# VectorE's position steps moved behind the first chunk's activation, x's first square shared between two engines, later transposes of x inside a block, and a 288-byte gap in SBUF

## What was changed

There are four parts, all within one kernel.

1. On VectorE the position steps are split in three. The integer split and its conversion to float stay at the start, with the low halves of blocks 6 and 7 now between and behind them. The distances, `near` and the mask move behind the activation of chunk 0, with the low halves of blocks 9, 10 and 11 between them. The low halves up to block 17 now stand ahead of the first one-hot step of the bias.
2. The square sum of x's first tile goes from ScalarE to VectorE; ScalarE keeps that of the second tile and the root. The counts that later squares wait for are smaller by one.
3. The second transposes of x ahead of the second FFN stood between its first and second block; they now stand in the middle of the second.
4. An unused tensor of 72 floats (288 bytes) per partition is allocated, which moves what is allocated after it.

```diff
@@ -102,6 +102,7 @@
 GATE_BANK = {name: 4 + n % 3 for n, name in enumerate(GATES)}
 MK_BANK = (6, 7, 6, 7, 6, 7, 6, 7)
 GAIN_MEM = 4
+GAP = 72
...
@@ -165,6 +166,7 @@
         bias, vm, ahead_bias, ahead_values = overlay(
             [("bias", [P, HEADS, KEYS + 1], F32)], [("vm", [P, MT, D], F32), ("ahead_bias", [P, 2, BLOCK], F32)],
             [("ahead_values", [P, 2, BLOCK], F32)])
+        sb("gap", [P, GAP])
         (sil, act, actT, begin, hot, inrange, rep,
          qtok, att, qT, pt, xqT, kz, vv, cv, ktok, gc, rbc, cuw, cuv, ahead_pad, ahead_weights, ahead) = overlay(
             [("sil", [P, 2, 2, FC], F32), ("act", [P, 2, 2, FC], F32), ("actT", [P, 2, 2, 2 * FC], F32R),
...
@@ -212,7 +214,7 @@
         tab_high = sem("tab_high")
 
         rooted, rstd_made = sem("rooted"), sem("rstd_made")
-        squared = sem("squared")
+        squared, halo_squared = sem("squared"), sem("halo_squared")
         qscale_made = sem("qscale_made")
         diag_made, rbc_mm, rbc_made = sem("diag_made"), sem("rbc_mm"), sem("rbc_made")
         h_high, h_low = sem("h_high"), sem("h_low")
...
@@ -457,7 +459,7 @@
             def both(src, kt, cols):
                 return [src[:, part, kt, cols] for part in range(2)]
 
-            def rows(step, blocks, outs, tokens, source, norm=None):
+            def rows(step, blocks, outs, tokens, source, norm=None, in_the_middle=None):
 
                 for b in blocks:
                     n = FIRST[step] + b
...
@@ -472,6 +474,8 @@
                         for o, cols in zip(outs, tokens):
                             ins = three(o, both(source, kt, cols), parts(n, k * HALF, (k + 1) * HALF),
                                         kt == 0, kt == DT - 1)
+                        if k == 0 and in_the_middle:
+                            in_the_middle()
                     ins.then_inc(block_done, 1)
 
             def columns(n, o, source, cols):
...
@@ -491,7 +495,7 @@
                     ins = pe.matmul(o[:, 0:CONV_TOK], w_low, hT[:, 0, kt, conv_tokens], start=False, stop=kt == DT - 1)
                 ins.then_inc(block_done, 1)
 
-            def gate_up(f, c, after_first_block):
+            def gate_up(f, c, in_second_block):
                 tiles = tiles_of(f)
                 if f == 0 and c >= 2:
                     pe.wait_ge(act_made, per_tile(f, c - 1 - (c == 2), 1))
...
@@ -499,9 +503,8 @@
                     pe.wait_ge(act_made, per_tile(f, c - 2, 0))
                 for b in range(4):
                     rows(("gu", f, c), (b,), [gu_bank(f, c, i) for i in range(len(tiles))],
-                         [tok(t) for t in tiles], hT, norm=3 * f if c == 0 else None)
-                    if b == 0:
-                        after_first_block()
+                         [tok(t) for t in tiles], hT, norm=3 * f if c == 0 else None,
+                         in_the_middle=in_second_block if b == 1 else None)
 
             def turn_act(f, c):
                 tiles = tiles_of(f)
...
@@ -577,9 +580,9 @@
                     pe.wait_ge(mk_made, j - 1)
                 columns(FIRST[("mk", j)], bank[MK_BANK[j]][:, 0:M], memhT, slice(0, M))
 
-            def ffn(f, after_first_block=lambda: None):
+            def ffn(f, in_second_block=None):
                 for c in range(CHUNKS):
-                    gate_up(f, c, after_first_block if c == 0 else lambda: None)
+                    gate_up(f, c, in_second_block if c == 0 else None)
                     if c == 0 and f == 0:
                         pe.wait_ge(made_consts, 3)
                     if c >= 1:
...
@@ -873,7 +876,11 @@
             emitted = HALVED
             keep(RAW)
             e.wait_ge(x_in, 16)
-            square_root((0, 1), 0, xs, 0)
+            e.activation(junk[:, :], xs[:, 1, :], ACT.Square, accum_out=ss[:, 1:2]).then_inc(squared, 1)
+            e.wait_ge(squared, 1)
+            e.wait_ge(halo_squared, 1)
+            e.wait_ge(eps_made, 1)
+            e.activation(rstd[:, 0, 0:2], ss[:, 0:2], ACT.Sqrt, bias=epst[:, 0:1], scale=1.0 / D).then_inc(rooted, 1)
 
             def ffn(f):
                 tiles = tiles_of(f)
...
@@ -1158,43 +1165,53 @@
             emitted = HALVED
             keep(SPLIT)
 
-            def look_at_positions():
-
-
-                steps = 0
-
-                def step(*made):
-
-                    nonlocal steps
-                    for ins in made:
-                        ins.then_inc(pos_step, 1)
-                    steps += len(made)
-                    e.wait_ge(pos_step, steps)
+            steps = 0
+
+            def step(*made):
+
+                nonlocal steps
+                for ins in made:
+                    ins.then_inc(pos_step, 1)
+                steps += len(made)
+                e.wait_ge(pos_step, steps)
+
+            def split_positions():
 
                 e.wait_ge(pos_in, 16)
                 step(e.tensor_scalar(ihigh[:, :], ipos[:, :], 16, None, ALU.arith_shift_right),
                      e.tensor_scalar(ilow[:, :], ipos[:, :], POS_HIGH - 1, None, ALU.bitwise_and))
+                keep(SPLIT + 1)
                 step(e.tensor_copy(fhigh[:, :], ihigh[:, :]), e.tensor_copy(flow[:, :], ilow[:, :]))
-                for d, f in ((dhigh, fhigh), (dlow, flow)):
+                keep(SPLIT + 2)
+
+            def square_halo():
+                e.wait_ge(x_in, 16)
+                e.scalar_tensor_tensor(out=sil[:, :, :, :].rearrange("p a b n -> p (a b n)"), in0=xs[:, 0, :], scalar=1.0,
+                                       in1=xs[:, 0, :], op0=ALU.mult, op1=ALU.mult, accum_out=ss[:, 0:1]
+                                       ).then_inc(halo_squared, 1)
+                reciprocal(0, (0, 1), 1)
+                keep(SPLIT + 3)
+
+            def distances():
+
+                for n, (d, f) in enumerate(((dhigh, fhigh), (dlow, flow))):
                     step(*[e.tensor_scalar(d[:, tok(t)], f[:, 0:P], f[:, 3 * P + 1 + t:3 * P + 2 + t], 1.0,
                                            ALU.subtract, ALU.mult) for t in range(2)],
                          e.tensor_scalar(d[:, KEYS:], f[:, P:3 * P], f[:, 3 * P:3 * P + 1], -1.0,
                                          ALU.subtract, ALU.mult))
-                keep(SPLIT + 1)
+                    keep(SPLIT + 4 + n)
                 step(e.tensor_scalar(wrap[:, :], dhigh[:, :], -0.5 * POS_HIGH, float(POS_HIGH), ALU.is_lt, ALU.mult))
                 step(e.tensor_tensor(dhigh[:, :], dhigh[:, :], wrap[:, :], ALU.add))
                 step(e.scalar_tensor_tensor(out=dhigh[:, :], in0=dhigh[:, :], scalar=float(POS_HIGH), in1=dlow[:, :],
                                             op0=ALU.mult, op1=ALU.add))
                 e.tensor_scalar(near[:, :], dhigh[:, 0:KEYS], -1.0, float(WINDOW), ALU.max, ALU.min
                                 ).then_inc(rel_made, 1)
-                keep(SPLIT + 2)
-                reciprocal(0, (0, 1), 1)
+                keep(SPLIT + 6)
 
                 step(e.tensor_scalar(wrap[:, KEYS:], dhigh[:, KEYS:], float(WINDOW), 1.0, ALU.is_lt, ALU.mult))
                 step(e.scalar_tensor_tensor(out=wrap[:, 0:KEYS], in0=dhigh[:, KEYS:], scalar=0.0, in1=wrap[:, KEYS:],
                                             op0=ALU.is_ge, op1=ALU.mult))
                 step(e.tensor_scalar(mask[:, :], wrap[:, 0:KEYS], -1.0, MASKED, ALU.add, ALU.mult))
-                keep(SPLIT + 3)
 
             def one_hot(r):
...
@@ -1256,6 +1273,8 @@
                         e.scalar_tensor_tensor(out=act[:, c % 2, i, :], in0=gu_bank(f, c, i)[:, FC:],
                                                scalar=rstd[:, 3 if f else 0, t:t + 1], in1=sil[:, c % 2, i, :],
                                                op0=ALU.mult, op1=ALU.mult).then_inc(act_made, 1)
+                    if f == 0 and c == 0:
+                        distances()
                     if c >= 1:
                         actT_low_of(c - 1)
                     if f == 0 and 3 <= c < 3 + BIAS_ROUNDS:
...
@@ -1268,13 +1287,16 @@
                               memx[:, :, :].rearrange("p a m -> p (a m)"),
                               memhT[:, 0, :, :].rearrange("p a m -> p (a m)")).then_inc(memh_low, 1)
                     if f == 0 and 2 <= c < 2 + BIAS_ROUNDS:
+                        if c == 2:
+                            keep(END[("down", f, 0)] + SPLIT - 2)
                         one_hot(c - 2)
                 keep(END[("down", f, CHUNKS - 3)] + SPLIT - 2)
                 if f == 0:
                     bias_evac(BIAS_ROUNDS - 1, 1)
                 actT_low_of(CHUNKS - 1)
 
-            look_at_positions()
+            split_positions()
+            square_halo()
             e.wait_ge(made_consts, 3)
             e.wait_ge(x_in, 16)
             ffn(0)
```

More of the change, by code:

```diff
@@ L896, in ffn @@
                         e.wait_ge(mem_in, 32)
-                        square_root((0, 1), 4, memtok, 2)
+                        square_root((0, 1), 4, memtok, 1)
                     if f == 0 and c == MEM_AT + 2:
```

(12 more changed lines are left out.)

## What the kernel has to compute

```python
x = x + 0.5 * swiglu_ffn(rms_norm(x, ffn1_norm[l]), ffn1_w_gu[l], ffn1_w_down[l])
h = rms_norm(x, mix_norm[l])
q, k, v, c_pre, b_post, u, g_attn, g_conv = split_cols(h @ w_in[l], IN_WIDTHS)
attn = sliding_window_gqa(q, k, v, positions, rel_bias, sinks[l])   # window 128, T5 bias from position distances
conv = b_post * short_conv(c_pre * u, conv_w[l])
merged = jax.nn.sigmoid(g_attn) * attn + jax.nn.sigmoid(g_conv) * conv
x = x + merged @ w_out[l]
x = x + memory_cross_attention(rms_norm(x, xattn_norm[l]), rms_norm(mem, mem_norm[l]),
                               xattn_wq[l], xattn_wkv[l], xattn_wo[l])
x = x + 0.5 * swiglu_ffn(rms_norm(x, ffn2_norm[l]), ffn2_w_gu[l], ffn2_w_down[l])
return rms_norm(x, final_norm)

# rms_norm(x, g) = x * rsqrt(mean(x * x) + EPS) * g
# swiglu_ffn(h, w_gu, w_down): gate, up = split(h @ w_gu); (silu(gate) * up) @ w_down
```

## Baseline

| | before |
|---|---|
| median of 3 runs | 505.98 us (505.51 to 506.11) |
| profiled execution, its own time | 506.34 us |
| span of the slowest core in it | 504.7 us (cores: 501.7 to 504.7) |
| TensorE busy | 490.0 us, 97% |
| VectorE busy | 383.5 us, 76% |
| ScalarE busy | 331.6 us, 66% |
| mean granted TensorE clock | 0.996 to 0.999 on the eight cores |
| HBM read | 124.53 MB, 248 GB/s over the span |

### Its profile

One profiled execution on the slowest core, in us unless ns is written; L12 is line 12 of the kernel. 1 busy time (PEld: TensorE's weight loads), 2 busy tenths in 40 slices (PEclk: granted clock), 3 DMA queues, 4 the chain that ended last, 5 costly groups with the idle time before them and its releaser, 6 DMA issues.

```text
span 504.7 us, 8358 instructions; the slowest of 8 cores (501.7 to 504.7 us)
## 1 busy us (share of the span) xinstructions
PE 490.0 (97%) x2528; PEld 414.1 (82%) x2528; DVE 383.5 (76%) x494; ACT 331.6 (66%) x471; POOL 40.0 (8%) x72
## 2 busy tenths in 40 slices
PE   7979999999999999999999999999899999999994
PEld 6758888888888888988999888889788878888883
DVE  3787565876987678667988987976934879998983
ACT  5586344437545434588787888767955889888882
POOL 1002210110110000101121001200000100000001
PEclk9999999999999999999999999999999999999998
DMA  7999977646755856549977797899899999997951
GB/s 221 325 341 278 289 230 260 187 143 215 192 188 178 236 157 218 167 111 298 284 237 243 242 253 254 241 337 337 234 331 343 330 319 333 317 286 241 330 192 43
DMA packets 34875, 125.67 MB, mean 249 GB/s; under 512 B 4176, under 2 KB 4304, under 8 KB 34448
## 3 DMA queue, kind: packets, MB, share of 16 engines
q1 hardware_dynamic: 31632, 114.57, 70.6%
q0 software_dynamic: 2912, 10.23, 8.0%
q10 hardware_dynamic: 288, 0.34, 0.2%
HBM read 124.53 MB, written 0.59 MB: 248 GB/s over the span
## 4 chain that ended last, share of the span: by engine, by line
PE 83%; DMA 7%; DVE 3%; issue 2%; ACT 2%; SPq 1%; ACTq 0%; DVEq 0%
PE bank L450 24%; PE bank L452 23%; PE bank L451 23%; DMA raw<-in_weights 7%; PE bank L490 4%; DVE wsp L1105 2%; PE bank L491 2%; PE bank L516 1%; PE bank L673 1%; PE bank L553 1%; ACT wsp L831 1%; SPq L355 1%; PE bank L777 1%; PE bank L659 1%; PE bank L758 1%
## 5 line engine op out<-in xcount | busy, mean ns | idle before, releaser
L831 ACT ACTIVATE wsp<-raw 128x1024 fp32r<-128x1024 f32 x204 | 212.7, 1059 | 98.4 <-PE bank L452 86.7
L1105 DVE TENSOR_TENSOR wsp<-raw,wsp 128x1024 fp32r<-128x1024 f32 x204 | 241.3, 1226 | 19.1 <-ACT wsp L831 18.0
L450 PE MATMUL bank<-wsp,hT 128*128 128x512 f32 x376 | 149.0, 396 | 5.6 <-DVE wsp L1105 3.7
L452 PE MATMUL bank<-wsp,hT 128*128 128x512 f32 x376 | 146.8, 390 | 0.0
L451 PE MATMUL bank<-wsp,hT 128*128 128x512 f32 x376 | 146.5, 390 | 0.0
L450 PEld LDWEIGHTS bank<-wsp,hT 128*128 128x128 f32 x376 | 70.6, 188 | 22.8 <-issue 8.9
L452 PEld LDWEIGHTS bank<-wsp,hT 128*128 128x128 f32 x376 | 70.6, 188 | 15.0
L451 PEld LDWEIGHTS bank<-wsp,hT 128*128 128x128 f32 x376 | 70.7, 188 | 13.8
L450 PE MATMUL bank<-wsp,actT 128*128 128x512 f32 x132 | 53.5, 406 | 0.0
L452 PE MATMUL bank<-wsp,actT 128*128 128x512 f32 x132 | 52.1, 395 | 0.0
L451 PE MATMUL bank<-wsp,actT 128*128 128x512 f32 x132 | 52.1, 394 | 0.0
(11 more groups left out here) (188 smaller groups left out, 580.6 us busy)
## 6 DMA issues: line engine op xcount, KB each, us to landing
raw<-in_weights SPq DMA_DIRECT2D x204, 512.0 KB, 6.9
begin<-in_weights SPq DMA_DIRECT2D x8, 384.0 KB, 8.1
ahead<-in_weights SPq DMA_DIRECT2D x3, 1024.0 KB, 12.1
rep<-rel_dram POOLq DMA_DIRECT2D x32, 64.0 KB, 5.8
xs<-in_x SPq DMA_DIRECT2D x1, 1024.0 KB, 18.4
begin<-in_mem POOLq DMA_DIRECT2D x1, 1024.0 KB, 9.9
begin<-in_memT POOLq DMA_DIRECT2D x1, 1024.0 KB, 15.2
ahead_bias<-in_weights POOLq DMA_DIRECT2D x1, 1024.0 KB, 12.1
```

What stands on the lines that cost most here:

```text
L450: pe.matmul(o, lhs[0], rhs[0], start=start, stop=False)
L452: return pe.matmul(o, lhs[1], rhs[0], start=False, stop=stop)
L831: e.activation(wsp[:, n % SPLIT, 0, :], come(n), ACT.Copy).then_inc(high_made, 1)
L1105: e.tensor_tensor(wsp[:, n % SPLIT, 1, :], come(n), wsp[:, n % SPLIT, 0, :].bitcast(F32), ALU.subtract).then_inc(low_made, 1)
```

## On the chip

The kernel now needs 0.82% less time.

The changed kernel takes 501.39 us (median of 5 runs, 500.94 to 503.32), against 505.98 us before. The ratio is 0.9918 with an interval of [0.9906, 0.9929], a gain of 3.6 to 4.8 us. The profiled execution took 501.26 us; the cores' spans are 498.5 to 499.7 us, where they were 501.7 to 504.7 us. The granted clock is 0.996 to 0.999 in both, so the clock has no part in this. In some executions of these kernels, the one before included, cores of one die had a lower granted clock and took longer; these are left out of every median and ratio here.

A forecast was written before the change was run, and what follows sets the result against it. The prediction took TensorE, 97% busy, to bound the kernel. It subtracted 2.6 us for the start and 0.4 us for the second FFN, with the gap at zero: 505.98 - 2.6 - 0.4 = 503.0 us, range 501.9 to 505.0.

The forecast's parts named there:

- the gap in SBUF: The unused 288-byte tensor, counted as zero gain.
- The start: TensorE's three waits near the start, for two low halves and chunk 0's activation: 2.6 us gained.
- The low halves of blocks 6 and 7: On VectorE, estimated done by 24.7 and 26.4 us, wanted by TensorE at 26.1 and 29.1 us; both waits go.
- The 2.75 us of waits: TensorE's waits near the start: 1.69 us for block 6's low half, 0.47 us for block 7's, 0.59 us for chunk 0's activation.
- the wait for the first activation: Root about 1.1 us earlier, activation ready near 32.1 us as TensorE ends block 7; 0.15 us of the wait left.
- The moved distances: Placed between low halves that end 1 to 2 us before TensorE wants them; nothing given back.
- the other case: Distance steps and low halves of blocks 9 to 13 too late, about 2.5 us new waits: 506.3 us; slower has chance 0.03.
- The transposes of x moved to the middle of a block: Second FFN: half a block, about 0.68 us, fills the 0.69 us wait for x; 0.3 us given back, net 0.4 us.
- The gains reached the end: TensorE hardly waits from 35 to about 300 us; requests in the DMA-bound stretch behind follow its progress, so the gain lasts.

## Afterwards

### Why the prediction was wrong

**The measured gain of 3.6 to 4.8 us has two causes of about equal size.** One is the start, where TensorE's waits for two low halves went away and the first activation came earlier. The other is the 288 bytes of unused SBUF, which made 444 matmuls on a core start every 227 to 228 ns instead of every 233 to 234 ns. The kernel before with nothing but these 288 bytes added took 503.68 us, 0.9958 of before [0.9944, 0.9973], about 2.1 us. The changed kernel without them took 502.98 us, 0.9947 [0.9930, 0.9963], about 2.7 us. That time is inside the predicted range; the 1.6 us below it belong to the 288 bytes.

- **The prediction counted the gap in SBUF as zero: this is the step that failed.** The gap is worth 2.1 us (1.4 to 2.8) when added to the kernel before, and the changed kernel with and without it differs by 1.6 us. The traces show where: 396 matmuls on actT and 48 on qT, 1.2 us in the first FFN, 0.3 us between the FFNs and 0.5 us in the second. The page before had the sign of it. The groups of matmuls of the same shape, 128x512, had a mean of 390 ns for hT in two of the three lines and 394 to 395 ns for actT in the same two, with the same shapes and the same moving operand.

- **What the gap changes is the distance between two operands.** With hT put 32 bytes further on, the distance from one start to the next went from 227 ns to 232 or 233 ns and the kernel to 506.78 us, about 5 us over the changed kernel. With the moving operand wsp, the halves of the weights, put 128 bytes further on, actT slowed to 231 to 232 ns at an address that had given 227 ns, and hT, moved along with wsp, kept 227 ns. The fast cases have the stationary operand at a multiple of 512 bytes from the moving one, the slow ones at 32, 128, 224, 320 or 384 bytes past one; 256 past one was not tried. The matmul's columns and the clock were the same throughout. The Trainium skill, page "TensorE: Matmul & The Clock Gate", section "Back-to-back issue gap", says that in a stream of weight loads and matmuls the spacing is set by both. This case fits that in so far as the spacing, 227 or 231 to 236 ns, changed with nothing but where the loaded operand lies against the streamed one; which of the two operations became longer was not seen, as the records of the weight loads are 188 ns long with and without the gap. It is no collision with the other engines: where none of them had anything running, the spacing on actT was 233 ns before and 227 ns after. Why the distance matters inside the chip was not measured.

- **The start: right in mechanism, somewhat large in size.** Forecast 2.6 us; by the profile TensorE of the median core was 2.1 us ahead of the kernel before at 44 us. That figure is uncertain by about 0.5 us, as x arrives at other times in every execution: with the start unchanged and only the 288 bytes added the median core was 0.5 us behind the kernel before at that point. From x's first square to the transposes of the first activation it took 8.0 us before, 5.6 us after, and 6.7 us with both squares on ScalarE, so the shared squares carry 1.1 us of it. The low halves of blocks 6 and 7 came as estimated, at 24.6 and 26.5 us, and those two waits went away. Two things were sized too favourably. The 2.75 us of waits were read from one core, and it had the most of all eight; summed the same way the others had 1.3 to 2.7 us. And the wait for the first activation, of which 0.15 us was to be left, stands at 0.6 to 1.2 us on six cores (none on two). The root, the high half that ScalarE makes before the silu and the table load follow x's arrival one after another, and the silu started at 30.99 us on the slowest core, whose TensorE had ended block 7 at 31.4 us and not at 32.1 us.

- **The moved distances cost nothing, as forecast.** In the changed kernel without the 288 bytes the median core was 2.0 us ahead at 44 us and 1.9 us at the end. On VectorE the first one-hot step of the bias waited 3.16 us for its data, now sent later, and TensorE did not wait for it. The 506.3 us that the prediction named for the other case does not follow from its terms: 503.0 us and 2.5 us of new waits are 505.5 us, and with the rest of the gain absorbed 505.98 us.

- **The transposes of x moved to the middle of a block: forecast 0.4 us, found about 0.06 us.** This is read from the traces; no run had this part alone. On the slowest cores TensorE's stretch from the first matmul of the second FFN's first block to the first of its third took 4.06 us before and 4.00 us after, and the median core's lead is 3.6 us on both sides of it. The transposes start 0.15 us after x is there in both, and from x to the third block's first matmul there are 2.0 us in both: transposes, ScalarE's high half, VectorE's low half. The block that used to follow the transposes just covered this chain. Half of it moved ahead filled the wait of 0.69 us and left one of 0.47 us, beside what a second interruption of the matmuls takes. The forecast had left 0.3 us for it where nearly all came back.

- **The gains reached the end, as forecast.** The lead of the median core hardly changes across the DMA-bound stretch around 320 to 350 us (without the 288 bytes 1.95 us before it and 1.90 us behind it). The forecast gave as the reason that the requests there follow TensorE's progress; no run tested that.

- **Luck in the size.** The time without the 288 bytes, 502.98 us, is the forecast of 503.0 us almost to the digit, while the traces give the start and the transposes 0.5 and 0.3 us less than forecast. In the profiles of the two kernels the slowest core's span went from 504.7 to 501.3 us and the median core's only from 502.6 to 500.8 us. So the agreement comes with the slowest core's extra 1.6 us, which no term of the forecast stood for.

- **The slowest core.** In the two profiled executions the slowest span fell by 5.0 us and the median core's by 3.8 us. Before, the slowest core had a wait of 1.35 us at 355 us where the seven others had 0.2 us; with one profile of each kernel it can't be said how often that happens.

### What to carry to other kernels

Compare the start-to-start pace of matmuls of the same shape between operand tensors. Where one group is some per cent slower with no wait (here 3%, 234 against 227 ns), try the distance between its two operands in SBUF with an unused tensor, which costs nothing but its bytes. And before filling a wait by moving work ahead of it, follow the chain behind the awaited item: if it is just covered by the work that is moved, the wait only changes its name. A sum of waits should be read on all cores and not on the slowest one alone.

### What was unexpected of the hardware

A shift of 288 bytes, with no instruction changed, was worth 0.4% of the kernel: 503.68 us, 0.9958 of before. The pace of a matmul of 512 columns at the full granted clock was 227 ns with its two SBUF operands at a multiple of 512 bytes from each other, and 231 to 236 ns at the other distances that were tried, while the address of neither decided it alone: actT at byte 179,840 had 227 ns against wsp at 49,280 and 232 ns against wsp at 49,408. Whether a distance 256 bytes past a multiple of 512 would do, and what in the chip makes the difference, stays open.
